# An encoder in float32: who makes the upper part of a weight tile, and where projection tiles stand among the feed-forward's

### Which function is being tuned?

```
for l in range(2):
    h = x @ w_in[l]                          # projections: aq, ak, av, bq, bk, bv, cx
    oa = swa_sink_attention(aq, ak, av)      # 6 heads, chunks of 64 and the chunk before
    ob = diff_attention(bq, bk, bv)          # 6 heads, causal by chunk, relative bias table
    oc = multiscale_pool(cx)
    mixed = concat(oa, ob, oc) @ w_o[l]
    x = layer_norm(ALPHA * x + mixed)
    x = layer_norm(ALPHA * x + (silu(g) * u) @ w_down[l])   # g, u = conv3(x @ w_up[l])
```

### Which lines change?

It has four parts.

1. `merge` no longer puts a `P`, `V` or `O` event between two parts of a `U` tile or of a `D` tile (`splits_tile`).
2. In two stretches, from the last `LM` of a half's layer 0 (`w` is 1) to the `AL` of its next attention, ScalarE makes the upper parts `w_hi` of the tiles (56 of 360: 30 and 26, numbers 115 to 144 and 205 to 230). It casts two halves of 512 columns, and it does so in its own program when the tile two places earlier begins (`CAST_AT`). GpSimd then only subtracts, and waits for ScalarE's count `w_cast` before quarters 0 and 2.
3. At the start, `N 2` (VectorE's masking) stands behind `ak` and `N 3` behind the first `V` tile.
4. The counts of landed tiles are now made in a table (`LANDED`), since two engines wait for them.

```
+def splits_tile(e):
+    return (e[0] == "U" and e[5] > 0) or (e[0] == "D" and e[4] % 4 > 0)
 ...
     for e in main:
         while n < len(other) and due + share(other[n]) * each <= had + 1e-9:
+            if other[n][0] in ("P", "V", "O") and splits_tile(e):
+                break
 ...
-    out += [("N", 0)] + first[9:11] + [("N", 1)] + first[11:15] + [("N", 2)] + first[15:16] + [("N", 3)]
+    out += [("N", 0)] + first[9:11] + [("N", 1)] + first[11:16] + [("N", 2)]
     for n, e in enumerate(first[16:]):
         out.append(e)
+        if n == 0:
+            out.append(("N", 3))
 ...
+def cast_on_act():
+    out, quiet = set(), False
+    for e in EVENTS:
+        if e[0] == "LM":
+            quiet = e[3] == 1 and e[1:3] != (DEPTH - 1, 0)
+        elif e[0] == "AL":
+            quiet = False
+        if quiet:
+            out.update(tiles_of(e))
+    return out
+
+ON_ACT = cast_on_act()
+CAST_AT = {}
+for n, t in enumerate(TILES):
+    if t in ON_ACT:
+        CAST_AT.setdefault(TILES[n - 2], []).append(t)
 ...
         def _(pool):
-                pool.wait_ge(landed[slot], arrived[slot].up(16 * dmas(tile)))
+                pool.wait_ge(landed[slot], LANDED[tile])
                 for q, cut in enumerate(cuts):
-                    nc.gpsimd.tensor_copy(w_hi[:, slot, cut], w_raw[:, slot, cut]).then_inc(s["w_high"], 1)
-                    pool.wait_ge(s["w_high"], 4 * n + q + 1)
+                    if tile not in ON_ACT:
+                        nc.gpsimd.tensor_copy(w_hi[:, slot, cut], w_raw[:, slot, cut]).then_inc(s["w_high"], 1)
+                        pool.wait_ge(s["w_high"], high.up())
+                    elif q % 2 == 0:
+                        pool.wait_ge(s["w_cast"], cast.up())
                     i = nc.gpsimd.tensor_tensor(w_lo[:, slot, cut], w_raw[:, slot, cut],
                                                 w_hi[:, slot, cut].bitcast(F32), ALU.subtract)
 ...
+            def cast_tiles(e):
+                for begun in tiles_of(e):
+                    for tile in CAST_AT.get(begun, ()):
+                        slot = SLOT[tile]
+                        act.wait_ge(landed[slot], LANDED[tile])
+                        for cut in (slice(0, 512), slice(512, 1024)):
+                            nc.scalar.copy(w_hi[:, slot, cut], w_raw[:, slot, cut]).then_inc(s["w_cast"], 1)
+
             for e in EVENTS:
                 kind = e[0]
+                cast_tiles(e)
```

More of the change, by code:

```diff
@@ L499, with landings @@
 NUMBER = {t: n for n, t in enumerate(TILES)}
+def cast_on_act():
[13 more added lines that the diff above has]
+        CAST_AT.setdefault(TILES[n - 2], []).append(t)
 def dmas(tile):
     return 2 if tile[0] == "V" or (tile[0] == "P" and tile[3][:2] == "aq") else 1
+def landings():
+    out, now = {}, [0] * SLOTS
+    for t in TILES:
+        now[SLOT[t]] += 16 * dmas(t)
+        out[t] = now[SLOT[t]]
+    return out
+LANDED = landings()
 class Count:
@@ L657, in encoder @@
             "out_ready", "stored", "tap0", "history", "gate", "prod", "hid_high", "hid_low",
-            "w_ready", "w_high", "dve_done", "ident_in", "small", "ratio_in", "stage_in", "pool_zero", "pool_w_in",
+            "w_ready", "w_high", "w_cast", "dve_done", "ident_in", "small", "ratio_in", "stage_in", "pool_zero", "pool_w_in",
             "rep_ready", "rep_stored", "near_landed", "near_masked", "near_stored",
@@ L857, in _ @@
         def _(pool):
-            arrived = [Count(landed[n]) for n in range(SLOTS)]
+            high, cast = Count(s["w_high"]), Count(s["w_cast"])
             for n, tile in enumerate(TILES):
                 slot = SLOT[tile]
-                pool.wait_ge(landed[slot], arrived[slot].up(16 * dmas(tile)))
+                pool.wait_ge(landed[slot], LANDED[tile])
                 cuts = [slice(c, c + 256) for c in range(0, 1024, 256)]
                 for q, cut in enumerate(cuts):
-                    nc.gpsimd.tensor_copy(w_hi[:, slot, cut], w_raw[:, slot, cut]).then_inc(s["w_high"], 1)
-                    pool.wait_ge(s["w_high"], 4 * n + q + 1)
+                    if tile not in ON_ACT:
[3 more added lines that the diff above has]
+                        pool.wait_ge(s["w_cast"], cast.up())
                     i = nc.gpsimd.tensor_tensor(w_lo[:, slot, cut], w_raw[:, slot, cut],
```

### Where does the old version spend its time?

The page is one execution under the profiler, slowest core; times in us unless marked ns, Lnnn a source line. Parts: engine busy times, 40 slices in busy tenths (PEclk is TensorE's granted clock), DMA queues, the critical chain, the costliest instruction groups (busy, mean ns, idle before and its releaser), DMA issues.

```text
span 2484.8 us, 32195 instructions
## 1 busy us (share of the span) xinstructions
PE 2362.2 (95%) x11352; PEld 1963.0 (79%) x11352; DVE 1409.2 (57%) x2947; ACT 809.0 (33%) x1705; POOL 1749.3 (70%) x2884
## 2 busy tenths in 40 slices
PE   8888899999999998999999998999999999999997
PEld 6767677888888886778888787778888877888885
DVE  4247546656565496236666288246666647645346
ACT  1025314555452121125553032034555412222221
POOL 6652377566666898766667789776556669989884
PEclk8988999999999999999999999999999999999998
DMA  5634233433323232343332233343333233333332
GB/s 180 206 98 128 95 102 97 123 102 98 85 77 97 91 111 82 122 119 96 102 100 87 92 110 94 119 119 102 94 89 94 68 94 94 112 109 119 100 95 76
DMA packets 325582, 259.61 MB, mean 104 GB/s; under 512 B 37611, under 2 KB 274479, under 8 KB 325423
## 3 DMA queue, kind: packets, MB, share of 16 engines
q1 hardware_dynamic: 318528, 251.39, 34.0%
q10 hardware_dynamic: 6895, 6.17, 0.8%
HBM read 236.81 MB, written 20.71 MB: 104 GB/s over the span
## 4 chain that ended last, share of the span: by engine, by line
PE 72%; DVE 11%; POOL 9%; DMA 3%; ACT 2%; issue 2%; SPq 0%; DVEq 0%; ACTq 0%
PE psum L888 37%; PE psum L1126 14%; POOL w_lo L867 6%; PE psum L914 6%; PE psum L1011 5%; PE psum L944 4%; POOL w_hi L865 3%; PE psum L967 3%; PE psum L998 3%; DVE room L1371 1%; DMA w_raw<-in_w_o 1%; DVE x_res L1704 1%; DMA w_raw<-in_w_up 1%; DMA w_raw<-in_w_in 1%; DVE conv L1480 1%
## 5 line engine op out<-in xcount | busy, mean ns | idle before, releaser
L867 POOL TENSOR_TENSOR w_lo<-w_raw,w_hi 128x256 fp32r<-128x256 f32 x1440 | 1143.9, 794 | 115.1
L865 POOL CAST w_hi<-w_raw 128x256 fp32r<-128x256 f32 x1440 | 675.2, 469 | 592.5 <-DMA w_raw<-in_w_up 300.6
L888 PE MATMUL psum<-x_hi,w_hi 128*128 128x512 f32 x1792 | 725.2, 405 | 27.8 <-POOL w_lo L867 18.1
L888 PE MATMUL psum<-x_hi,w_lo 128*128 128x512 f32 x1792 | 706.2, 394 | 0.0
L888 PE MATMUL psum<-x_lo,w_hi 128*128 128x512 f32 x1792 | 706.2, 394 | 0.0
L1126 PE MATMUL psum<-w_hi,hid 128*128 128x512 f32 x1408 | 443.9, 396 | 8.4 <-DVE x_res L1704 4.6
L888 PEld LDWEIGHTS psum<-x_hi,w_hi 128*128 128x128 f32 x1792 | 341.5, 191 | 107.7 <-POOL w_lo L867 26.0
L888 PEld LDWEIGHTS psum<-x_hi,w_lo 128*128 128x128 f32 x1792 | 341.1, 190 | 74.7
L888 PEld LDWEIGHTS psum<-x_lo,w_hi 128*128 128x128 f32 x1792 | 342.1, 191 | 67.2 <-issue 1.2
L1480 DVE SCALAR_TENSOR_TENSOR conv<-psum,prm_all,conv 128x511 f32<-128x511 f32 x176 | 131.6, 748 | 403.3 <-ACT conv L1288 403.2
L1126 PEld LDWEIGHTS psum<-w_hi,hid 128*128 128x128 f32 x1408 | 261.0, 189 | 63.3 <-DVE hid L1507 7.2
(11 more groups left out here) (135 smaller groups left out, 2547.9 us busy)
## 6 DMA issues: line engine op xcount, KB each, us to landing
w_raw<-in_w_up SPq DMA_DIRECT2D x176, 512.0 KB, 3.7
w_raw<-in_w_down SPq DMA_DIRECT2D x88, 512.0 KB, 3.6
w_raw<-in_w_in SPq DMA_DIRECT2D x36, 512.0 KB, 3.9
w_raw<-in_w_o SPq DMA_DIRECT2D x32, 512.0 KB, 3.6
qk_scratch<-stage_qk SPq DMA_DIRECT2D x48, 256.0 KB, 3.2
q_stack<-qk_scratch SPq DMA_DIRECT2D x72, 128.0 KB, 2.8
k_stack<-qk_scratch SPq DMA_DIRECT2D x36, 256.0 KB, 4.9
w_raw<-in_w_in SPq DMA_DIRECT2D x16, 384.0 KB, 3.5
```

The source lines that it names most:

```text
L865: nc.gpsimd.tensor_copy(w_hi[:, slot, cut], w_raw[:, slot, cut]).then_inc(s["w_high"], 1)
L867: i = nc.gpsimd.tensor_tensor(w_lo[:, slot, cut], w_raw[:, slot, cut], w_hi[:, slot, cut].bitcast(F32), ALU.subtract)
L888: mm = nc.tensor.matmul(o, w, v[:, k, :], start=(k == 0 and w is wh and v is x_hi[h]), stop=(k == KT - 1 and w is wl))
```

### What were the times without the change?

| what | before |
|---|---|
| three runs | 2492.73, 2485.75, 2489.14 us, median 2489.14 |
| profiled execution | 2487.38 us, of it span 2484.8 us (2.6 us lie around it) |
| PE busy | 2362.2 us, 95% of the span |
| PEld busy | 1963.0 us, 79% |
| DVE, ACT, POOL busy | 1409.2, 809.0, 1749.3 us (57%, 33%, 70%) |
| mean granted TensorE clock | 0.978 of full speed |

### Faster or slower?

The edit saved 1.7% of the run time.

The changed kernel takes 2448.2 us (median of 4 runs, 2444.89 to 2450.28) against 2488.46 us before (4 runs): a ratio of 0.9834, 95% interval 0.9818 to 0.985. That is 40 us; the prediction was 2447.

A forecast was written before the change was run, and what follows sets the result against it. TensorE, busy for 2362.2 of 2484.8 us, was taken as the bound, with only time without matmul starts to gain. Terms of 6.8 + 10.0 + 14.4 + 10.5 = 41.7 us off 2487.38 gave 2447 us, range 2430 to 2468.

The forecast's parts named there:

- Term 1: At the start, copies of `ak` ahead of the masks: `V 1` starts at about 89.4, not 96.26; 6.8 us gained.
- Term 2: In three `O` stretches, 12.4 us over pace, whole tiles end the waits: 10.0 us gained, bounds 6 and 12.5.
- I take the waits as gone: In the `O` stretches, at least eight pieces of TensorE work, 10.9 us, now cover a slot's 8.3 us.
- The wait at the first `LO` in layer 0: Behind half 1's mixing, VectorE's norm chain of about 11 us against 9.3 us of TensorE work: new wait, about 1.7 us.
- Terms 3 and 4: In the two projection stretches' later parts, ScalarE's casts gain 14.4 us in the first and 10.5 in the second.
- `bk2` with `W`: In the projection stretches, both come right behind `bq2` and share its ring: 0.7 us taken off, bounds 0 and 3.
- `V 0` behind `ak`: In the first projection stretch, `V 0` follows `ak`, whose copies on ScalarE take 1.5 us: 1.3 us net taken off.
- late casts: Taken off: 2 us in the first projection stretch, 2 in the second for one tile behind a waiting `high_part`.
- rival C: GpSimd's saved work also shortens VectorE's in the VectorE-full parts, 4.5 us each: 2438 us; chance 0.13.
- B: Rival: in the projection stretches casts come too late where ScalarE waits for VectorE, halving that gain: 2459 us; chance 0.22.
- E: Rival: casts delay ScalarE's first tap of `U` tiles, which frees PSUM, so the kernel is slower: 2506 us; chance 0.06.
- D: Rival: at the start, `O` and projection stretches the waits only move, so little is gained: 2483 us; chance 0.06.

The follow-up runs named there:

- gpsimd_too: The changed kernel, but GpSimd makes the upper parts of the 56 tiles once more behind ScalarE's; 2471.54 us, ratio to before 0.9931.
- whole_only: The changed kernel with masks and casts undone, so only `P`, `V` and `O` tiles between whole tiles; 2467.91 us, ratio to before 0.9922.
- casts_only: The changed kernel with order of tiles and masks as before, so only ScalarE casting the 56 tiles; 2476.67 us, ratio to before 0.9954.
- masks_only: The changed kernel with whole tiles and casts undone, so only VectorE's masking moved at the start; 2479.86 us, ratio to before 0.9968.
- casts_first: The changed kernel, but ScalarE issues the casts next in its order ahead of `high_part`, not behind; 2443.36 us, ratio to before 0.9816.
- more_casts: The changed kernel with ScalarE casting from the first `O` tile of the mixing on, 91 tiles for 56; 2453.79 us, ratio to before 0.9854.

### Why was the prediction right, and where it was not?

The time fell as forecast, but the number came nearer than its terms. Term by term, with the sections before minus after:

| term | forecast | measured |
|---|---|---|
| 1, start | 6.8 | 6.75 (ak to V 1) |
| "V 1 to U" | 0 | 4.3, with the same instructions |
| 2, `O` stretches | 10.0 | 6.1 (O1 2.7, O2 2.6, O3 0.8) |
| 3 and 4, projection stretches | 24.9 | 22.5 (S1 14.7, S2 7.8) |

By the windows that the forecast priced, which leave out the VectorE-full parts, term 2 brought 9.6 us less 4.0 of new waits outside them, 5.6, and terms 3 and 4 brought 12.5 and 6.7 (for 14.4 and 10.5). So terms 2 to 4 fell some 10 us short of their 34.9; 3.0 us came from the VectorE-full parts and 4.3 from "V 1 to U", where the forecast had nothing. That this nearly made up for it is luck.

**Term 1** has the right size, but not by the wait that it named. `ak` began 0.75 us later than before, and `V 1` started at 90.26 where 89.4 was forecast. The forecast let `V 1` wait for its split, which it left at 89.24, and took `V 0` at pace once it starts early. In the profile the split is ready at 87.57, and `V 0`, with eight steps at half clock, ends later than that. The two errors make up for each other. That the split is the next limit behind the clock is seen in gpsimd_too, where no step of `V 0` is at half clock and TensorE waits for the split of `V 1`:

```profile
92.52 0.50 PE L991 MATMUL psum<-w_hi,x_hi 128*128 128x512 f32 x1 [1.70 <-POOL w_lo L914]
```

In the eleven profiles with the masks behind `ak` (the changed kernel and ten experiments) this section takes 14.5 to 15.8 us, in the three without 20.0 to 24.3.

**"V 1 to U"** was 4.3 us shorter after, but TensorE, VectorE and ScalarE run the same instructions there in the same order in all fourteen profiles, and GpSimd splits the same tiles. whole_only and casts_only, whose masks stand as before, have 272.3 and 273.1 us there, masks_only and gpsimd_too, with the masks moved, 276.1 and 276.9. The granted clock of that stretch tells them apart: before and masks_only have 0.93, the changed kernel and whole_only 0.96.

```profile
96.26:373.06 276.80, 244.17 (x1216) 204.13 (x1214) 142.73 (x465) 81.12 (x245) 142.19 (x239) 0.93 0.37 108
```

```profile
87.50:363.58 276.08, 244.37 (x1216) 204.50 (x1215) 143.10 (x465) 81.19 (x245) 147.57 (x250) 0.93 0.39 113
```

```profile
97.16:369.43 272.27, 239.31 (x1216) 199.95 (x1214) 143.19 (x465) 81.11 (x245) 143.43 (x242) 0.96 0.38 109
```

These are the kernel before, masks_only and whole_only. So the 4.3 us are not an edit's work in that stretch. Whether they go with the one execution that was profiled or with the kernel is not shown, as each kernel has one profile. Against pure chance speak the medians: masks_only, whole_only and casts_only are 8, 20 and 11 us faster than before, which adds up to the 40 of the whole change, while the sections outside "V 1 to U" account for 35. What decides the clock there stays open.

**Term 2** failed at the step "I take the waits as gone". The old waits did go: the `O` stretches are at pace but for the two new waits between the groups (1.5 us idle, 1.6 over pace), which I had not seen because before a piece of a `U` tile stood there. The wait at the first `LO` in layer 0 came as forecast (2.0 us for 1.7), and a second of 0.5 in layer 1; and behind the last norm another 1.5 us of waiting for VectorE was new. The count of the cover ahead of that first `LO` was right (42 matmuls for 41); the other places weren't counted. The term's own sum doesn't close either: 12.4 less 1.7 is 10.7, and nothing is said for the other 0.7. Of the 2.7 us of O1 in the table, 1.7 belong to the VectorE-full part.

**Terms 3 and 4** have nearly the right size under a wrong heading: I put all of it on the casts. Alone, whole tiles bring 10.1 us in S1 and S2 and casts 10.2, together 22.5. The step that failed is the reading that these stretches are bound by GpSimd's work per tile (4.7 us against 2.9): I had TensorE's waits for GpSimd in view, and not that GpSimd was idle for landings for 30.6 us between them in S1. The terms that were taken off were seen rightly, and mostly too small (us over pace): `bk2` with `W` 1.3 us in each stretch for 0.7, `V 0` behind `ak` 1.8 for 1.3, late casts 2.3 and 4.7 for 2 and 2. ScalarE also waited for landings ahead of its casts more than was thought: 23 times, 77 us together by the list of waits, while TensorE's own waits for GpSimd in the two stretches are 6.3 us. The late cast in the second stretch hit another tile (`bk0`) than the one I had computed, by the very mechanism; casts_first shows it. The VectorE-full parts, which I left as they were, gave 1.7 and 1.3 us, with GpSimd's work there down from 37.56 and 31.23 to 23.09 and 19.22 us. That is 3 of rival C's 9 us, but not by C's sign: `LO`'s split on VectorE, which was to come down to 0.7 us, has a median of 1.04 us in the first part (0.88 before) and 1.13 in the second (1.05 before), four of them in each. What gave the 3 us is not shown.

The Trainium skill, page "SBUF — State Buffer", section "SBUF: two separate sides", says that on the engines' side only the pair of ports that VectorE and GpSimd share causes contention, and that ScalarE never waits on anyone. The trace agrees on both: 609 to 647 ns for all 112 casts of ScalarE, 66 of them beside an instruction of VectorE, and 1.93 us for GpSimd's cast beside a mask of 2.19 us, against 0.40 elsewhere.

The rivals: B was there as a mechanism and cost 7 us in the two stretches, not half of the terms, and showed again in more_casts; E did not appear in the changed kernel, where TensorE's list has one wait for a tap, VectorE's, of 0.2 us, as before; D was wrong.

### What carries over to other kernels?

When an engine is late, look at its idle time too: what it waits for then (here landings, held back by slots) is a second cause with its own cure, and the two cures add up. Whoever packs work closer together should list, for each pair that becomes neighbours, what the second one needs from the first through other engines; each such pair here (`O` and `O`, `bq2` and `W`, `ak` and `V 0`, the mixing and `LO`) became a wait of 1 to 2 us. On an engine that runs in order, work that others wait for belongs ahead of the instruction that blocks. And compare two profiles section by section against a third that lacks the edit: 4 of the 39 us between this pair lie where both kernels run the same instructions, at another granted clock.

### What was not expected of the hardware?

In the changed kernel TensorE was idle for 2.1 us ahead of `V 0`, and eight of the steps behind it, from the second on, are at half clock: 0.43 us each, later ones 0.23 (timeline of TensorE). The window has a clock of 0.76.

```profile
83.13 0.52 PE L988 MATMUL psum<-w_hi,x_hi 128*128 128x512 f32 x1 [2.09 <-DVE k_a L726]
83.45 0.63 PE L988 MATMUL psum<-w_hi,x_lo 128*128 128x512 f32 x1
83.88 0.63 PE L988 MATMUL psum<-w_lo,x_hi 128*128 128x512 f32 x1
...
87.09 0.39 PE L988 MATMUL psum<-w_hi,x_lo 128*128 128x512 f32 x1
87.31 0.39 PE L988 MATMUL psum<-w_lo,x_hi 128*128 128x512 f32 x1
```

The same place came out otherwise in other kernels. All eleven profiles with the masks behind `ak` have 2.1 to 2.4 us of idle time there; nine of them have seven to nine such steps, which begin at the second to the sixth matmul, and two, gpsimd_too and more_casts, have none, at a clock of 1.00. Behind the wait of 1.47 us between `O` groups the matmuls step by 0.23 us. So in these traces the length of the idle time doesn't settle by itself whether the clock falls, and what else does is not shown.
